# Two-layer trunk with experts: layers written out, the first tokens by a one-hot product, four more ring places

## The diff under test

- The loop over the layers is a Python loop, so both layers stand in the program; names of buffers carry the layer.
- The mixer's weight buffer `raw` (two halves of 16 KB per partition) lives for the whole kernel, and its halves are ring places 8 to 11. `e_raw` has 6 places instead of 10. Places 8 to 11 are loaded in the mixer once the output projection's weights have been split, places 12 to 17 in the router, so all 18 are loaded ahead.
- The first pair's tokens aren't gathered: VectorE compares each token's rank in experts 0 and 1 with the slot numbers (`onehot`), and TensorE multiplies `x`, still in SBUF, with it, 8 x 4 products of 128x128. The other pairs are gathered into two alternating buffers.
- Tokens are no longer scaled before the products; the RMSNorm scale is applied to the gate product inside the Silu and to the up product in the multiplication behind it.
- `prod`, `rank` and the token part of `at` move from the router to the expert block, behind `onehot`; the product that gives the weights moves behind expert 0's gate and up products.

```diff
+        raw = T["raw"]
@@ mixer, sync
             for half in range(2):
+                sp.wait_ge(sem["lo_split"], KT * (N_IN + 1 + half))
+                for n in range(IN_ARENA + IN_RAW * half, IN_ARENA + IN_RAW * (half + 1)):
+                    load_piece(sp, l, T, args, sem, n)
@@ router
-            for n in range(IN_ARENA, BEFORE):
+            for n in range(IN_MIXER, BEFORE):
                 load_piece(sp, l, T, args, sem, n)
...
-            for k in range(2):
-                last = dve.tensor_tensor(prod[:]..., ov[:, :, k, :], cumr[:], ALU.mult)
-            link(last)
-            link(dve.tensor_reduce(rank[:]..., prod[:], AX.X, ALU.add))
+            dve.scalar_tensor_tensor(T["held"][:], cumr[:, :, 0:2], 1.0, both[:, :, 0:2], ALU.add, ALU.mult)
...
-            for t in range(TT):
-                last = dve.tensor_scalar(T["at"][:, 2 * t:2 * t + 2, 0:NE], one[:, 2 * t:2 * t + 2, :],
-                                         cst("token")[:, t:t + 1], None, ALU.mult)
-            link(last)
@@ the ring
-BEFORE = 15
+IN_RAW = 2
+IN_MIXER = IN_ARENA + 2 * IN_RAW
+BEFORE = SLOTS
@@ experts, sync
-            sp.wait_ge(sem["gathered"], 16)
-            for n in range(BEFORE, SLOTS):
-                load_piece(sp, l, T, args, sem, n)
@@ experts, gpsimd
-            gather(0)
-            for q in range(1, PAIRS):
-                pool.wait_ge(sem["rows_scaled"], q)
+            gather(1)
+            pool.wait_ge(sem["weights_found"], 1)
+            for q in range(2, PAIRS):
+                pool.wait_ge(sem["gathered"], 16 * (q - 1))
+                pool.wait_ge(sem["xh_turned"], q - 1)
                 gather(q)
@@ experts, tensor
+            pe.wait_ge(sem["onehot_ready"], 1)
+            for kt in range(KT):
+                for t in range(TT):
+                    last = pe.matmul(xT[:, P * kt:P * kt + P], x[:, t, :].rearrange("p (f k) -> p k f", k=KT)[:, kt, :],
+                                     onehot[:, t, :], start=(t == 0), stop=(t == TT - 1))
+                if kt == KT // 2 - 1:
+                    last.then_inc(sem["half_turned"], 1)
+            last.then_inc(sem["xh_turned"], 1)
             pe.wait_ge(sem["hit_ready"], 1)
             ...
             last.then_inc(sem["tokens_found"], 1)
+            pe.wait_ge(sem["xs_ready"], 1)
+            for half in range(2):
+                gate_up_half(0, half)
             pe.wait_ge(sem["gates_ready"], 1)
             ...
             last.then_inc(sem["weights_found"], 1)
-            turn_x(0)
-            pe.wait_ge(sem["xs_ready"], 1)
-            for half in range(2):
-                gate_up_half(0, half)
             body(0, 1)
@@ experts, scalar
-                act.activation(act_g[CAP:P, :], gu[e % 2][0:CAP, :], ACT.Silu)
+                act.activation(act_g[CAP:P, :], gu[e % 2][0:CAP, :], ACT.Silu, scale=scale_all[0:CAP, e:e + 1])
-            def scale_rows(q):
-                ...
-                act.activation(xh[:], xg[:], ACT.Copy, scale=scale_of[:, q:q + 1])
@@ experts, vector
-                dve.tensor_tensor(hid[CAP:P, :], act_g[CAP:P, :], gu[e_par][CAP:P, :], ALU.mult)
+                dve.scalar_tensor_tensor(hid[CAP:P, :], gu[e_par][CAP:P, :], scale_all[CAP:P, e:e + 1], act_g[CAP:P, :],
+                                         ALU.mult, ALU.mult)
+            def first_tokens():
+                for half in range(2):
+                    dve.wait_ge(sem["xh_turned" if half else "half_turned"], 1)
+                    k = slice(4 * half, 4 * half + 4)
+                    last = dve.tensor_tensor(xs[:, k, :], xT.rearrange("p (k s) -> p k s", k=KT)[:, k, :],
+                                             each(T["ffn_w"][:, k], P), ALU.mult)
+                last.then_inc(sem["xs_ready"], 1)
...
+            dve.tensor_tensor(onehot.rearrange(...), spread(cst("count")[:, 1:CAP + 1], 2 * TT), each(held_rank, CAP),
+                              ALU.is_equal).then_inc(sem["onehot_ready"], 1)
...
@@ trunk
-        with nc.Fori(0, DEPTH) as l:
+        for l in range(DEPTH):
```

More of the change, by code:

```diff
@@ L83 @@
 for _name, _w in [("ident", 128), ("stack", CAP), ("causal", 128), ("ones", 128),
-                  ("rows", 128), ("count", 128), ("token", TT), ("experts", NE), ("groups", NG), ("limits", MAX_ROUNDS)]:
+                  ("count", 128), ("token", TT), ("experts", NE), ("groups", NG), ("limits", MAX_ROUNDS)]:
     CONST[_name] = (_n, _n + _w)
@@ L101, in constants @@
     put("ones", np.ones((P, P)))
-    put("rows", np.tile(np.arange(CAP), (P, 2)))
     put("count", np.tile(np.arange(P), (P, 1)))
@@ L288, in sb @@
         def sb(name, shape, dt=F32):
-            return ctx.enter_context(nc.sbuf_tensor(name, [P] + shape, dt))
-        raw = sb("raw", [2, KT, 512])
+            return ctx.enter_context(nc.sbuf_tensor(f"{name}_{l}", [P] + shape, dt))
+        raw = T["raw"]
         w_hi = sb("w_hi", [RING, 512], F32R)
@@ L1226, in router_block @@
         both = sb("both", [TT, NE], BF16)
-        cumr = sb("cumr", [TT, NE])
-        prod = sb("prod", [TT * 2, NE])
+        cumr = T["cumr"]
         over = sb("over", [MAX_ROUNDS])
@@ L1231, in router_block @@
         e_f = sb("expert", [TT, 2])
-        rank = T["rank"]
         block = ctx.enter_context(nc.Block())
@@ L1308, in _ @@
             dve.tensor_tensor(e2[:], e2[:], scale[:], ALU.mult).then_inc(sem["exp_args"], 1)
-            for k in range(2):
-                last = dve.tensor_tensor(prod[:].rearrange("p (t k) e -> p t k e", k=2)[:, :, k, :], ov[:, :, k, :],
-                                         cumr[:], ALU.mult)
-            link(last)
-            link(dve.tensor_reduce(rank[:].rearrange("p t k -> p (t k)"), prod[:], AX.X, ALU.add))
+            dve.scalar_tensor_tensor(T["held"][:], cumr[:, :, 0:2], 1.0, both[:, :, 0:2], ALU.add, ALU.mult)
             link(dve.tensor_reduce(most[:, 0:1], side[1][:, 0:NE], AX.X, ALU.max))
@@ L1346, in place @@
     n = n % SLOTS
-    return T["arena"][:, HALF_W * n:HALF_W * (n + 1)] if n < IN_ARENA else T["e_raw"][:, n - IN_ARENA, :]
+    if n < IN_ARENA:
+        return T["arena"][:, HALF_W * n:HALF_W * (n + 1)]
+    if n < IN_MIXER:
+        i, half = divmod(n - IN_ARENA, IN_RAW)
+        return T["raw"][:, i, :, :].rearrange("p k n -> p (k n)")[:, HALF_W * half:HALF_W * (half + 1)]
+    return T["e_raw"][:, n - IN_MIXER, :]
 UNITS_OF = [(0, "up", 0), (0, "up", 1)]
@@ L1398, in sb @@
         def sb(name, shape, dt=F32):
-            return ctx.enter_context(nc.sbuf_tensor(name, [P] + shape, dt))
-        xg = sb("xg", [D])
+            return ctx.enter_context(nc.sbuf_tensor(f"{name}_{l}", [P] + shape, dt))
+        rank = sb("rank", [TT * 2])
         xs = sb("xs", [KT, P])
-        with nc.sbuf_tensor("hit", [P, 2 * TT, P], F32R) as hit:
+        xg_own = sb("xg", [D])
+        with nc.sbuf_tensor(f"hit_{l}", [P, 2 * TT, P], F32R) as hit:
             pass
-        xh = sb("xh", [D])
+        xg = [sb("xg_hit", [D]), xg_own]
         idx = sb("idx", [PAIRS], I32)
+        prod = xs[:].rearrange("p k s -> p (k s)")[:, 0:2 * TT * NE].rearrange("p (t e) -> p t e", e=NE)
         act_g = sb("act_g", [DE])
         hid = act_g
+        onehot = act_g[:].rearrange("p (t s) -> p t s", t=TT)
         hs = sb("hs", [FT, CAP])
@@ L1418, in small @@
             return T["arena"][:, spare_at[0] - n:spare_at[0]]
-        token_of, empty, scale_of = small(PAIRS), small(PAIRS), small(PAIRS)
+        token_of, empty = small(PAIRS), small(PAIRS)
         weight_of, scale_all = small(NE), small(NE)
         scale_hi = sb("scale_hi", [TT], F32R)
[L1423 to L1426, removed]
+        scale_lo, psum_, gidx = small(TT), small(TT), small(TT)
+        gate = small(2 * TT).rearrange("p (t k) -> p t k", k=2)
         gate_hi = sb("gate_hi", [2 * TT], F32R)
-        gate_lo = sb("gate_lo", [2 * TT])
+        gate_lo = small(2 * TT)
         one, pgrp, e2 = T["one"], T["group_parts"], T["e2"]
@@ L1457, in gather @@
             def gather(pair):
-                pool.indirect_dma_start(xg[:], None, T["rows"],
+                pool.indirect_dma_start(xg[pair % 2][:], None, T["rows"],
                                         bass.IndirectOffsetOnAxis(ap=idx[:, pair:pair + 1], axis=0),
                                         bounds_check=S - 1, oob_is_err=False).then_inc(sem["gathered"], 16)
-            pool.memset(xg[:], 0.0).then_inc(sem["rows_cleared"], 1)
+            pool.memset(xg[1][:], 0.0).then_inc(sem["rows_cleared"], 1)
             pool.wait_ge(sem["rows_cleared"], 1)
             pool.wait_ge(sem["idx_ready"], 1)
-            gather(0)
-            for q in range(1, PAIRS):
-                pool.wait_ge(sem["rows_scaled"], q)
+            gather(1)
[3 more added lines that the diff above has]
+                pool.wait_ge(sem["xh_turned"], q - 1)
                 gather(q)
-            pool.wait_ge(sem["rows_scaled"], PAIRS)
+            pool.wait_ge(sem["xh_turned"], PAIRS)
```

(64 more changed lines are left out.)

## The program it belongs to

```python
def expert_block(args):                 # xb: the tokens of one expert, 1024 features
    xb, e = args
    hb = jax.nn.silu(xb @ w_gate[e]) * (xb @ w_up[e])     # w_gate, w_up: 1024 x 512
    return hb @ w_down[e]                                 # w_down: 512 x 1024
# h = RMSNorm(x) is the input; each token's two results are weighted by its gates and added to x
x = x + hier_moe(rmsnorm(x, norm_ffn[l]), ...)
```

## Baseline

| | |
|---|---|
| time, median of 3 runs | 1624.34 us (1623.24 to 1625.39) |
| the profiled execution: time, span | 1622.24 us, 1620.2 us |
| TensorE busy | 1468.8 us (91%) |
| VectorE busy | 754.5 us (47%) |
| ScalarE busy | 466.0 us (29%) |
| read from HBM | 463.10 MB, 290 GB/s over the span |
| 1 MiB expert pieces, issue to landing | 26.3 to 27.3 us |

### One profiled run, no edit

How to read it: one execution, slowest core, us unless ns; L and a number is a source line. 1 busy time by engine, 2 the same in 40 slices (tenths; PEclk the granted TensorE clock), 3 DMA queues, 4 the chain that set the end, 5 groups by cost and what they waited for, 6 DMA issues and landing times. The chain is left out here.

```text
span 1620.2 us, 19842 instructions
## 1 busy us (share of the span) xinstructions
PE 1468.8 (91%) x7576; PEld 842.1 (52%) x7576; DVE 754.5 (47%) x1518; ACT 466.0 (29%) x844; POOL 48.5 (3%) x54
## 2 busy tenths in 40 slices
PE   4999999679999999999879899995999999989995
PEld 4778787633434333333357788884343434433332
DVE  4474557333444434334436745644244444433435
ACT  4534544312121121111245345533111112111112
POOL 1000000010000000000010000000000000000000
PEclk9999999879999999999989999997899999999998
DMA  6212117399999999999641212155999999999994
GB/s 225 78 40 79 59 53 274 126 363 419 418 420 418 419 418 419 420 418 420 250 157 40 79 59 92 53 234 215 384 419 419 418 420 418 419 419 419 419 419 179
DMA packets 87701, 462.38 MB, mean 285 GB/s; under 512 B 11184, under 2 KB 24240, under 8 KB 38320
## 3 DMA queue, kind: packets, MB, share of 16 engines
q1 hardware_dynamic: 82992, 452.64, 69.0%
q0 software_dynamic: 4608, 8.40, 1.4%
HBM read 463.10 MB, written 6.29 MB: 290 GB/s over the span
## 5 line engine op out<-in xcount | busy, mean ns | idle before, releaser
L1663 DVE TENSOR_TENSOR x<-x,side 128x512 f32<-128x512 f32 x256 | 163.9, 684 | 269.7 <-PE side L1520 269.7
L1490 PE MATMUL pz<-arena,xs 128*64 128x512 f32 x1088 | 251.5, 606 | 10.7 <-DMA arena<-in_expert_w_up 7.6
L1490 PE MATMUL pz<-e_raw,xs 128*64 128x512 f32 x960 | 221.6, 604 | 18.8 <-DMA e_raw<-in_expert_w_up 18.7
L1608 ACT ACTIVATE y_hi<-pz,arena 64x512 fp32r<-64x512 f32 x128 | 87.4, 683 | 325.3 <-PE side L1520 223.2
L486 PE MATMUL pz<-w_hi,a_hi 128*128 128x384 f32 (+1 forms) x448 | 168.5, 376 | 3.7 <-ACT arena L792 1.7
L1597 ACT ACTIVATE act_g<-pz 64x512 f32<-64x512 f32 x64 | 37.8, 590 | 448.2 <-PE pz L1490 448.2
L1503 PE MATMUL pz<-e_raw,hs 128*64 128x512 f32 x704 | 164.2, 598 | 1.2 <-DVE hs L1649 1.2
L486 PE MATMUL pz<-w_hi,a_lo 128*128 128x384 f32 (+1 forms) x448 | 161.2, 360 | 0.0
L486 PE MATMUL pz<-w_lo,a_hi 128*128 128x384 f32 (+1 forms) x448 | 160.7, 359 | 0.0
L934 DVE SCALAR_TENSOR_TENSOR w_lo<-raw,norm_w,w_hi 128x384 fp32r<-128x384 f32 (+1 forms) x128 | 81.5, 648 | 156.4 <-ACT w_hi L746 156.1
L1490 PEld LDWEIGHTS pz<-arena,xs 128*64 128x64 f32 x1088 | 75.0, 138 | 146.2 <-issue 139.8
(11 more groups left out here) (264 smaller groups left out, 1654.3 us busy)
## 6 DMA issues: line engine op xcount, KB each, us to landing
e_raw<-in_expert_w_down SPq DMA_DIRECT2D x88, 1024.0 KB, 27.0
arena<-in_expert_w_gate SPq DMA_DIRECT2D x68, 1024.0 KB, 26.3
arena<-in_expert_w_up SPq DMA_DIRECT2D x68, 1024.0 KB, 27.1
e_raw<-in_expert_w_gate SPq DMA_DIRECT2D x60, 1024.0 KB, 26.7
e_raw<-in_expert_w_up SPq DMA_DIRECT2D x60, 1024.0 KB, 27.1
arena<-in_expert_w_down SPq DMA_DIRECT2D x40, 1024.0 KB, 27.3
raw<-in_w_in SPq DMA_DIRECT2D x12, 1536.0 KB, 6.7
raw<-in_w_out SPq DMA_DIRECT2D x4, 2048.0 KB, 7.7
```

The costliest lines, as they stand in the source:

```text
L1490: last = pe.matmul(gu[e_par][CAP * w:CAP * w + CAP, :], xs[:, kt, CAP * e_par:CAP * e_par + CAP], source[w][:, 512 * k:512 * k + 512], sta ...
L1608: act.activation(y_hi[CAP * par:CAP * par + CAP, 512 * c:512 * c + 512], yp[rows, :], ACT.Copy, scale=weight_of[rows, b:b + 1]).then_inc(s ...
L1663: dve.tensor_tensor(to, to, sum_of(q, i), ALU.add).then_inc(sem["combined"], 1)
```

## On the chip

The kernel needs nearly the same time, 0.45% less.

The changed kernel takes 1616.6 us (median of 11 runs, 1612.84 to 1619.56) against 1624.34 us before (median of 11 runs, 1620.14 to 1627.02): a ratio of 0.9955, with a 95% interval of 0.9944 to 0.9966. That is 7.3 us less (1624.34 x 0.0045), 5.5 to 9.1 us by the interval. The prediction was 1610 us, so the direction held and the time lies in its range, but only half of the expected 14.3 us came. The profiled execution took 1616.59 us, with a span of 1614.8 us.

A forecast was written before the change was run, and what follows sets the result against it. The weight stream was taken to bound each layer, through the first load for a freed ring place. The sum was 1624.3 - 13.6 (two layers) - 1 (written-out layers) = about 1610 us, 8 times in 10 between 1603 and 1619.

The forecast's parts named there:

- The weight stream ends each expert stage: Expert stages: the weight stream ends last, so a layer ends a fixed time after the first freed-place load, issued at 345.70 us.
- Loading 18 pieces ahead instead of 15 only fills an idle queue: Weight loads: 174 pieces are left after the first freed-place load in either kernel, so three more ahead only fill idle time.
- The expert block starts 1.5 us earlier: Start of the expert block: about 1.5 us earlier, put at 323.2 us, since the router loses `prod`, `rank` and `at`.
- 64 instructions at 0.13 us at full clock and 0.246 us at half clock: One-hot product on TensorE: 16 x 0.246 + 48 x 0.13 = 10.2 us, ending at 334.0 us.
- VectorE's preparation, about 7 us, hides behind the product: Expert block: about 7 us of preparation hidden; then index product and weighting 1.1 us, and expert 0's first half 3.4 us.
- The first load goes out 6.8 us earlier in each layer: First load for a freed ring place: near 338.9 us, 6.8 us earlier, 13.6 us over two layers.
- The written-out layers save about 1 us: Layer boundary: writing out the layers may save about 1 us.
- The strongest way to no gain: One-hot product at half clock throughout, 15.7 us; expert products 1.2 us later, about 1627 us; within 0.2% 0.07, slower 0.07.

## Looking back

### Why the prediction was right in direction and twice too large

The main cause of the small gain is the one-hot product. It takes 15.53 us in layer 1 and 15.55 us in layer 2 where the prediction counted 10.2 us, because TensorE reads `x` as its stationary operand (the one that the weight loads bring in) with every eighth column; so the way to the first load for a freed ring place hardly got shorter. With neighbouring columns, and nothing else changed, the product took 10.27 us and the kernel 1604.03 us, some 10 us less than the change as it is. What gain there is comes from two parts of about 3 us each, the written-out layers and the rebuilt expert stage.

- *The weight stream ends each expert stage, so a layer ends a fixed time after the first load that waits for a freed place.* Right. Behind that load the DMA share is 1.01 at 419 GB/s in both kernels. From the first such load to the load of the final norm's weights, late in the same stage, it is 439.03 us before (345.70 to 784.73) and 439.37 us after (344.83 to 784.20), and 439.41 us with neighbouring columns (336.60 to 776.01). When neighbouring columns brought that load forward, the whole time followed.
- *Loading 18 pieces ahead instead of 15 only fills an idle queue.* Right: with 15 pieces ahead the changed kernel took 0.9942 of the time before, against 0.9955 with 18, intervals overlapping.
- *The expert block starts 1.5 us earlier, since the router loses work.* Nearly right. Counted from the router's first ScalarE instruction, VectorE's first in the block came at 12.05 us before (324.86 - 312.81) and 10.76 us after (324.07 - 313.31), 1.3 us less. In the profile of the change the mixer had ended 0.5 us later, so the clock time moved by 0.8 us only.
- *64 instructions at 0.13 us at full clock and 0.246 us at half clock, with 4 us at half clock, are 10.2 us.* This is the step that failed, by the price at full clock. It was 0.243 us an instruction from first to last (15.53 / 64): 22 instructions in 5 us at a mean clock of 0.65, 23 at 1.00. The prices came from transposes: at full clock from one that read neighbouring columns (weight loads of 140 ns in the median), at half clock from one that read every eighth (193 ns over all its groups). The loads of the one-hot product took 336 ns. With neighbouring columns they took 192 ns in the median, and the same 64 instructions ran in 10.27 us. That this is the forecast sum is in part luck: some 6 us of it were at half clock and not 4 (an estimate from a mean clock of 0.50 up to 325 us and of 0.71 from 325 to 330 us), and the instructions were cheaper than forecast at either clock, 24 in 5 us at 0.50 and 37 in 4 us at 1.00.
- *VectorE's preparation, about 7 us, hides behind the product; 1.1 us later the expert products start, and 3.4 us after that the first load goes out.* Nearly right: the preparation ended at 330.70 us, 6.63 us after its start, and the product at 340.35 us. The expert products started 0.78 us after that, and the first load went out 3.70 us later.
- *The first load goes out 6.8 us earlier in each layer.* It went out 1.4 us earlier after the router's start in layer 1 (32.89 us before, 31.52 after). With the columns side by side it was 26.24 us (336.60 - 310.36), 6.65 us earlier: about the forecast size. The forecast itself holds a slip of 0.4 us a layer: it put that load near 338.9 us, but its terms, a product that ends at 334.0 us, then 1.1 and 3.4 us, end at 338.5 us. In the second layer of the profiled change the clock fell once more during the first expert products (mean 0.70 from 1132 to 1137 us), and the distance was 32.62 us against 32.64 before; with the loop put back it was 31.08 us, so that loss is not in every execution. With neighbouring columns it was 24.32 us. The two layers' 6.65 and 8.32 us and the 3.1 us of the written-out layers make 18.1 us, against 17.7 us measured for that kernel (1623.47 x 0.0109).
- *The written-out layers save about 1 us.* Too little. Alone they gave a ratio of 0.9981, about 3.1 us (1.6 to 4.5); the pause between the layers fell from 5.15 to 1.52 us. The rest of the change, with the loop kept, gave 0.9984, about 2.6 us (0.6 to 4.5). Each is some two fifths of the 7.3 us.
- *The strongest way to no gain was a clock that stays at half through the product, 15.7 us.* The size came nearly true, 15.53 us, and by another cause: the clock rose to 1.00, and the weight loads kept the product at that pace. The expert products did start 1.07 us later than before, near the 1.2 us of that case (whose own terms, a product of 15.7 us from 323.8 us on and 1.1 us behind it, end at 340.6 us, only 0.5 us later), but at full clock, which won back 1.9 us (from start to first load 5.64 us before, 3.70 after).

The Trainium skill, "SBUF — State Buffer", section "Door 1: The DMA port swizzle", says that SBUF is read in lines of 16 bytes and that an access which crosses to a new line pays for it, so that fp32 can be strided freely up to four elements only. Every eighth column is 32 bytes apart, and the loads of 336 against 192 ns agree in direction. So do the transposes: 192 ns a load at every eighth column, 140 ns from neighbouring ones. But at full clock eight transposes at every eighth column took 1.06 us, and eight from neighbouring ones 1.03 us, so the step alone does not foretell the price.

For the pause between the layers "Runtime: NRT & Kernel Launch" of the Trainium skill, section "Instruction fetch mechanics", has a rule: a taken branch to code outside the fetched pages must wait for a transfer of it. The trace agrees as far as it goes, with 6 packets of one instruction queue between 811 and 830 us in the loop kernel and none in the changed one. With the loop put back into the change there were 6 again (809 to 828 us), and with the layers alone written out none (811 to 830 us). That these packets are what the 3.6 us waited for was not tried by itself.

What stays open: why a transpose with the same step keeps its pace at full clock and the product does not. And the whole, 0.9955, and its two parts, 0.9965 together, can't be told apart by their intervals, so whether the parts help each other is not known.

### What to carry to other kernels

When the end of a stage is set by a transfer stream, price a change by the moment at which the first buffer comes free, and ask of the new chain to it which instruction group is longest. Take the price of a matrix product from rows with the same kind of instruction and the same reading of both operands: a transpose was no stand-in for an fp32 product here, and a busy weight-load row that does not shorten when the clock rises is a sign that the load sets the pace. Price a loop's own turn-round from the idle time in front of its first instruction; here it was worth about as much as the rebuilt stage (3.1 against 2.6 us).

### What the runs showed of the hardware that was not expected

- An fp32 product of 128x128x128 with its stationary operand read at every eighth column loads weights in 336 ns, and goes hardly faster at full clock than at half: 0.243 us an instruction over both levels (15.53 / 64), 22 instructions in 5 us at a mean clock of 0.65 and 23 at 1.00. From neighbouring columns a load takes 192 ns in the median and up to 333 ns, and the pace follows the clock, 24 instructions in 5 us at 0.50 and 37 in 4 us at 1.00.
- Transposes that read at the same step load in 192 ns and keep their pace at full clock: eight took 1.06 us, and 1.03 us from neighbouring columns.
- The hardware loop over the layers costs 3.6 us of idle time at one layer boundary (5.15 against 1.52 us from the last reciprocal to the next mixer).
